# A decoder trunk on one core: the triangular inversion ahead of the GLA steps, on three engines

### Which function is being tuned?

```python
# RWKV-7: 4 heads x 64, step by step; the kernel does it in chunks of 64 tokens
sa = einsum('bhvk,bhk->bhv', state, a_t)
state = state * w_t[:, :, None, :] + sa[..., None] * b_t[:, :, None, :] + v_t[..., None] * k_t[:, :, None, :]
out_t = einsum('bhvk,bhk->bhv', state, r_t)
...
# GLA: 6 heads x 64, chunks of 64 tokens
q_in = q * jnp.exp(b)
k_in = k * jnp.exp(-b)
k_end = k * jnp.exp(b_last[:, :, None] - b)
att = jnp.where(causal, jnp.einsum('bnihk,bnjhk->bnhij', q_in, k_in), 0.0)
o_intra = jnp.einsum('bnhij,bnjhv->bnihv', att, v)
# o_inter: q_in times the state before the chunk; state = state * decay + k_end^T v
o = (o_intra + o_inter); o = o * rsqrt(mean(o * o) + eps) * norm_g; o = o * silu(og)
```

### Which lines change?

Only order changes. On TensorE, the turning of the GLA keys and the GLA products come one level of the inversion later, the fifth product comes ahead of the first GLA step, and the last two GLA steps, the GLA output within the chunks and its norm are spread between the solves and the pairwise products. ScalarE and VectorE follow: the copy of the second product stands ahead of the GLA exponentials, the copies of the solves ahead of the GLA squares and of the GLA norm, the second and third update ahead of the GLA work, and two memsets stand ahead of level 0.

```diff
--- before.py
+++ after.py
@@ -1102,28 +1102,28 @@
                 invert_product(l, 1)
                 invert_update(l, 1)
                 invert_product(l, 2)
-                gla_token_major(l)
                 invert_update(l, 2)
                 invert_product(l, 3)
-                gla_pairwise(l)
+                gla_token_major(l)
                 invert_update(l, 3)
                 invert_product(l, 4)
+                gla_pairwise(l)
                 invert_update(l, 4)
+                invert_product(l, 5)
                 gla_scan(l, 0)
-                invert_product(l, 5)
+                invert_update(l, 5)
                 gla_scan(l, 1)
-                invert_update(l, 5)
-                gla_scan(l, 2)
                 pe.wait_ge(S("y_updated"), l * 10 + 10)
                 pairwise(l, 1, None, Kt, At)
+                gla_scan(l, 2)
+                rwkv_solve_nv(l)
                 gla_scan(l, 3)
-                gla_inside(l)
-                rwkv_solve_nv(l)
                 pe.wait_ge(S("scan_inputs"), 4 * l + 4)
                 pairwise(l, 2, None, Bt, ym)
+                gla_inside(l)
                 pairwise(l, 3, None, Kt, ym)
+                rwkv_solve_c(l)
                 gla_norm(l)
-                rwkv_solve_c(l)
                 rwkv_scan(l)
                 group_norm(l)
                 out_block(l, 6)
@@ -1338,31 +1338,32 @@
 
                 take_values(5)
                 take_product(1)
+                take_product(2)
                 act.wait_ge(S("gcs_ready"), l + 1)
                 a(gE[:, :], gU[:, :], ACT.Exp, scale=1.0 / 16)
                 a(gEi[:, :], gU[:, :], ACT.Exp, scale=-1.0 / 16).then_inc(S("gdecay_ready"), 1)
-                take_product(2)
+                take_product(3)
                 act.wait_ge(S("ktok_done"), l + 1)
                 for t in range(NT):
                     last = a(ktok[:, t, :], bank[6 + t][:, 0:384], ACT.Copy)
                 last.then_inc(S("ktok_taken"), 1)
-                for lev in range(3, 6):
+                for lev in range(4, 6):
                     take_product(lev)
+                act.wait_ge(S("nv_done"), l + 1)
+                a(flat(nv), bank[4][:, :], ACT.Copy).then_inc(S("nv_taken"), 1)
+                act.wait_ge(S("wt_done"), l + 1)
+                a(flat(wt), bank[5][:, :], ACT.Copy).then_inc(S("wt_taken"), 1)
                 act.wait_ge(S("go_done"), l + 1)
                 a(gS[:, 0:512], bank[0][:, :], ACT.Copy)
                 a(gS[:, 512:768], bank[1][:, 0:T], ACT.Copy)
                 a(gU[:, 0:512], bank[0][:, :], ACT.Square)
                 a(gU[:, 512:768], bank[1][:, 0:T], ACT.Square).then_inc(S("go_squared"), 1)
-                act.wait_ge(S("nv_done"), l + 1)
-                a(flat(nv), bank[4][:, :], ACT.Copy).then_inc(S("nv_taken"), 1)
-                act.wait_ge(S("wt_done"), l + 1)
-                a(flat(wt), bank[5][:, :], ACT.Copy).then_inc(S("wt_taken"), 1)
+                act.wait_ge(S("c_done"), l + 1)
+                a(flat(c0), bank[4][:, :], ACT.Copy).then_inc(S("c_taken"), 1)
                 act.wait_ge(S("gvar_done"), l + 1)
                 a(gE[:, 0:512], bank[6][:, :], ACT.Ln, scale=1.0 / HD, bias=epsr[:, 0:1])
                 link(a(gE[:, 512:768], bank[7][:, 0:T], ACT.Ln, scale=1.0 / HD, bias=epsr[:, 0:1]))
                 a(gE[:, :], gE[:, :], ACT.Exp, scale=-0.5).then_inc(S("gstd_ready"), 1)
-                act.wait_ge(S("c_done"), l + 1)
-                a(flat(c0), bank[4][:, :], ACT.Copy).then_inc(S("c_taken"), 1)
                 a(og[:, :, :].rearrange("p a t -> p (a t)"), og[:, :, :].rearrange("p a t -> p (a t)"), ACT.Silu)\
                     .then_inc(S("og_ready"), 1)
                 use_ln_exp()
@@ -1725,6 +1726,8 @@
                     soft_scale(h)
                     if h < 4:
                         soft_max(h + 2)
+                v.memset(gst[:, :, :], 0.0)
+                v.memset(qkf[:, 0:12 * CH], 0.0)
 
                 for g in range(2):
                     dve.wait_ge(S("pair_done"), l * 8 + g + 1)
@@ -1781,24 +1784,21 @@
                         .then_inc(S("gstate_ready"), 1)
 
                 update_inverse(1)
+                update_inverse(2)
                 dve.wait_ge(S("gdecay_ready"), l + 1)
                 q3 = gqk[:, 0:3, :].rearrange("p a t -> p (a t)")
                 k3 = gqk[:, 3:6, :].rearrange("p a t -> p (a t)")
                 tt(k3, k3, gEi[:, :], ALU.mult)
                 stt(q3, q3, 0.125, gE[:, :], ALU.mult, ALU.mult).then_inc(S("gk_ready"), 1)
-                v.memset(gst[:, :, :], 0.0)
-                v.memset(qkf[:, 0:12 * CH], 0.0)
                 v.tensor_copy(lgc[:, :, :], gE[:, :].rearrange("p (a t) -> p a t", a=GP)[:, :, CH - 1::CH])\
                     .then_inc(S("gstate_ready"), 1)
                 dve.wait_ge(S("gstate_ready"), l * (NCH + 1) + 1)
-                update_inverse(2)
+                update_inverse(3)
                 take_gla_pairs()
-                update_inverse(3)
                 update_inverse(4)
                 gla_state(0)
+                update_inverse(5)
                 gla_state(1)
-                update_inverse(5)
-                gla_state(2)
 
                 for n, (dst, mask) in ((1, (MT, "strict")), (2, (T1, "incl")), (3, (X, "incl"))):
                     for g in range(2):
@@ -1808,8 +1808,8 @@
                         b = bank[2 + g][:, 0:4 * CH].rearrange("p (m c) -> p m c", m=4)
                         tt(dst[:, g, :, :], b, C(mask, CH).unsqueeze(1).to_broadcast(m4), ALU.mult)\
                             .then_inc(S("pair_taken"), 1)
-                    if n == 1:
-                        gla_state(3)
+                    if n < 3:
+                        gla_state(n + 1)
 
                 def gla_output():
```

### What did one profiled run look like?

One profiled execution on the slowest core, in us unless ns is written; L12 is line 12 of the kernel. 1 busy time (PEld: TensorE's weight loads), 2 busy tenths in 40 slices (PEclk: granted clock), 3 DMA queues, 4 the chain that ended last, 5 costly groups with the idle time before them and its releaser, 6 DMA issues.

```text
span 1708.2 us, 31028 instructions
## 1 busy us (share of the span) xinstructions
PE 1635.7 (96%) x12676; PEld 1467.4 (86%) x12676; DVE 1238.0 (72%) x1788; ACT 1005.0 (59%) x1586; POOL 19.9 (1%) x25
## 2 busy tenths in 40 slices
PE   5997979999899899999999999999999999999997
PEld 5877869999877777899999998999999999998996
DVE  5735245555465433798988988988998988988996
ACT  4533233334444321677767777777777777777775
POOL 0002000000000200000000000000000000000000
PEclk9998789999999989899999999999999999999999
DMA  6421023445343103599999999999999999999992
GB/s 235 174 106 39 18 94 132 178 179 183 142 161 111 63 2 131 211 373 367 358 349 334 362 355 361 354 351 339 364 359 370 352 337 352 353 362 360 354 359 98
DMA packets 40964, 430.67 MB, mean 252 GB/s; under 512 B 4944, under 2 KB 5072, under 8 KB 6016
## 3 DMA queue, kind: packets, MB, share of 16 engines
q1 hardware_dynamic: 40784, 428.66, 66.9%
q0 software_dynamic: 48, 0.13, 0.1%
HBM read 427.72 MB, written 1.05 MB: 251 GB/s over the span
## 4 chain that ended last, share of the span: by engine, by line
PE 93%; DVE 4%; ACT 1%; issue 1%; DMA 0%; SPq 0%; DVEq 0%; ACTq 0%
PE bank L984 37%; PE bank L998 18%; PE bank L856 8%; PE bank L479 7%; PE bank L867 4%; PE bank L792 3%; PE bank L466 2%; PE bank L1053 1%; PE bank L964 1%; PE bank L1035 1%; PE bank L443 1%; PE bank L512 1%; PE bank L765 1%; DVE ring_low L1593 1%; PE bank L684 0%
## 5 line engine op out<-in xcount | busy, mean ns | idle before, releaser
L984 PE MATMUL bank<-w_high,x_low 128*96 128x256 f32 x1792 | 503.0, 281 | 0.0
L984 PE MATMUL bank<-w_high,x_high 128*96 128x256 f32 x1792 | 502.2, 280 | 0.0
L1993 DVE TENSOR_TENSOR ring_low<-ring,w_high 128x1024 fp32r<-128x1024 f32 x256 | 301.3, 1217 | 26.6 <-ACT w_high L1446 25.7
L984 PEld LDWEIGHTS bank<-w_high,x_high 128*96 128x96 f32 x1792 | 291.2, 163 | 15.9 <-issue 0.2
L984 PEld LDWEIGHTS bank<-w_high,x_low 128*96 128x96 f32 x1792 | 290.9, 162 | 0.0
L984 PE MATMUL bank<-ring_low,x_high 128*96 128x256 f32 x1024 | 288.7, 282 | 0.0
L1446 ACT ACTIVATE w_high<-ring 128x1024 fp32r<-128x1024 f32 x256 | 256.2, 1054 | 0.1
L1993 DVE TENSOR_TENSOR lent_low<-lent,w_high 128x1024 fp32r<-128x1024 f32 x192 | 225.5, 1214 | 9.2 <-ACT w_high L1446 9.2
L984 PE MATMUL bank<-lent_low,x_high 128*96 128x256 f32 x768 | 215.7, 281 | 0.0
L1446 ACT ACTIVATE w_high<-lent 128x1024 fp32r<-128x1024 f32 x192 | 192.4, 1056 | 0.0
L984 PEld LDWEIGHTS bank<-ring_low,x_high 128*96 128x96 f32 x1024 | 166.5, 163 | 8.7
(11 more groups left out here) (327 smaller groups left out, 2958.5 us busy)
## 6 DMA issues: line engine op xcount, KB each, us to landing
ring<-in_moe SPq DMA_DIRECT2D x128, 1536.0 KB, 8.6
lent<-in_moe SPq DMA_DIRECT2D x96, 1536.0 KB, 8.5
ring<-in_ffn SPq DMA_DIRECT2D x22, 1536.0 KB, 6.6
ring<-in_w_in SPq DMA_DIRECT2D x18, 1536.0 KB, 6.4
ring<-in_w_out SPq DMA_DIRECT2D x4, 1536.0 KB, 6.2
ring<-in_w_out SPq DMA_DIRECT2D x2, 1024.0 KB, 4.8
ring<-in_w_in SPq DMA_DIRECT2D x2, 576.0 KB, 3.8
cst<-in_const SPq DMA_DIRECT2D x1, 1136.5 KB, 8.7
```

The costliest lines, as they stand in the source:

```text
L984: last = mm(bank[4 + par][0:CAP, 0:2 * P], x_parts[e // 2 % 2][x][:, 4 * q + k, e % 2, :], w[y], start=(q + k + x + y == 0), stop=(q == 1 ...
L1993: tt(half(low_slot(c % MRING), q), half(slot(c % MRING), q), w_high[:, c % 2, q, :], ALU.subtract).then_inc(S("low_ready"), 1)
```

### What were the times without the change?

| what | value |
|---|---|
| median of three runs | 1707.47 us (1704.73 to 1709.92) |
| the profiled execution's own time, and its span | 1709.96 us, 1708.2 us |
| TensorE (PE) busy | 1635.7 us, 96% |
| VectorE (DVE) busy | 1238.0 us, 72% |
| ScalarE (ACT) busy | 1005.0 us, 59% |
| GpSimd (POOL) busy | 19.9 us, 1% |
| share of the chain that ended last | PE 93%, DVE 4%, ACT 1%, issue 1% |
| granted clock, 140 to 160, 160 to 180, 180 to 200 us (layer 0) | 0.83, 0.73, 0.68 |
| granted clock, 580 to 600, 600 to 620, 620 to 640 us (layer 1) | 0.83, 0.74, 0.91 |

### Faster or slower?

| | before | after |
|---|---|---|
| median | 1707.76 us (1704.73 to 1709.92, 4 runs) | 1696.18 us (1694.97 to 1696.57, 4 runs) |
| profiled execution, span | 1708.2 us | 1693.1 us |
| TensorE busy | 1635.7 us | 1626.8 us |
| TensorE idle (span less busy) | 72.5 us | 66.3 us |

What follows compares the result with a forecast made beforehand. TensorE's own queue was taken to bound the stretch between attention heads and RWKV scan. Shorter waits (5.5 us) plus clock (2.5 us) gave 8 us less: 1699.5 us, range 1691.5 to 1706.5.

Steps and rivals of the forecast that it cites:

- What removes a wait: Between attention heads and RWKV scan: shorter TensorE waits save 2.7 us per layer, 5.5 us for both.
- The copy's wait ahead of the scan: Before the RWKV scan: the 1.47 us after the last product go, as the copy now precedes the GLA norm.
- The wait for the decayed keys: In the inversion: TensorE's 2.41 us wait stays, moving behind the third product because the keys come about as much later.
- three waits for a GLA state: At the GLA steps, each near 0.76 us: other products fill about two, saving 1.3 us more per layer.
- The clock: 6 us at half clock from 610 us: denser work may avoid it in one layer of two, 2.5 us more.
- The feared rival: Late keys delay level three; half clock covers levels three and four, 3 us more per layer: 1713 us; chance slower 0.09.

Runs made afterwards that it cites:

- The first half alone: Kernel before, with inversion levels up to the fourth update ahead of GLA keys, products and two memsets, the rest from the first GLA step unchanged: 1705.43 us, ratio 0.9985.
- The second half alone: Kernel before, with the changed order only from the first GLA step on, levels, keys and products ahead of it unchanged: 1697.58 us, ratio 0.9941.

### Why was the forecast right in direction and range, and which of its terms was wrong?

The kernel took 1696.18 us where 1699.5 us was forecast (range 1691.5 to 1706.5). The gain was 11.6 us, the sum gave 8.

**The main cause.** TensorE idles less ahead of dense work, and so keeps its full clock there. Of the 15.1 us between the profiled executions 6.2 are idle time and 8.9 are the same 12,676 products running faster. (These two executions lie further apart than the medians do.) The largest single part is one pair: with only the solve's last product and its copy placed ahead of the GLA norm in the kernel before, the time fell from 1707.96 to 1700.59 us; with only that pair put back in the new kernel it rose from 1696.18 to 1702.31 us. And it works mostly through the clock: with that wait left as long as it was, and filled with two products that nobody reads, the kernel before took 1701.95 us, against 1708.29 us. Over eight traces of two layers each, the first output block behind the scan's first step took 3.65 us in all eight layers where that wait was gone or filled, and 5.03 to 5.34 us in seven of the eight where TensorE waited there 0.74 to 1.47 us.

**What removes a wait.** Right in total, and partly by luck. The sum had 5.5 us less idle time; between the first pairwise product and the scan it was 5.2 us, 2.15 in layer 0 and 3.08 in layer 1. The parts were off. The copy's wait ahead of the scan went as forecast, but the sum had 1.47 us in each layer, and in layer 0 it was 0.79 us. The wait for the decayed keys was said to stay and shrank from 2.4 to 1.5 us. Of three waits for a GLA state two were said to go; one did (2.4 us down to 1.7), because VectorE starts each state only when TensorE's step is done and takes three instructions of 0.56 us for it, and the products placed in between take only 0.97 to 1.15 us. The sum also had 1.3 us a layer for two such waits of 0.76 us, which are 1.5 us. The waits of the products on the inversion's updates rose from 0.9 to 1.2 us.

**The clock.** This term failed: mis-sized and misplaced. It had 2.5 us, from the half-clock stretch behind the GLA steps, which denser work might avoid in one layer of two. That stretch was not avoided in either. The forecast also took it as 6 us long, from one row of layer 1. Half-clock time in the profiled executions, in windows of 0.5 us, from the first pairwise product of each layer on, to 230 us in layer 0 and 715 us in layer 1 (us, rounded to 0.5):

| half clock | before, layer 0 / 1 | after, layer 0 / 1 |
|---|---|---|
| behind the turned keys | 7 / 7 | 0 / 0 |
| behind the GLA steps | 20.5 / 10 | 17 / 17 |
| at the scan's first output block | 3.5 / 3.5 | 0 / 0 |
| behind the scan | 3.5 / 3.5 | 0 / 3.5 |
| where the experts are chosen | - / 13.5 | - / 7 |

Behind the turned keys six transposes took 1.54 us before and take 0.87 after. But in layer 1 the longer drop behind the GLA steps takes that back: from the first pairwise product to the scan TensorE is busy 44.4 us, where it was 43.8 before, and only the waits make this stretch shorter. At the scan's first output block 5.34 us of work became 3.65 in each layer. In the part where the experts are chosen, which nobody touched, the drop is shorter, and from the last output blocks of layer 1 to the end the kernel took 2.3 us less. The sum had priced the wait ahead of the scan as its own length; it was the start of a drop that cost another 1.7 us in each layer.

The Trainium skill, page "TensorE: Matmul & The Clock Gate", section "What's actually happening", says that the throttled clock is the default and activity releases it, and that there are two levels, 1.2 and 2.4 GHz. The trace agrees on the two levels: windows read 0.50 or 1.00, with values between only where one changes. It agrees in part on activity: filled waits kept 1.00, but after the change layer 1 ran 15 us at 0.50 to 0.52 with TensorE busy 2.94 to 3.00 of every 3 us.

**The feared rival**, late keys with levels three and four at half clock, did not come about: all of that ran at 1.00.

**What each half gave.** The first half alone took 1705.43 us (1699.21 to 1709.41), 2.5 us less: it kept the clock behind the keys, but in its trace the drop behind the GLA steps lasts 20 us in layer 0 and 17 in layer 1, and the one at the first output block stays. The second half alone took 1697.58 us, 10.4 us less. The parts do not add up: filling the wait for the keys gave 7.3 us in the kernel before, though the first half, which also keeps the clock there, gave 2.5. In the trace with that wait filled, of one of its faster executions, the drop behind the GLA steps lasts 7 us in each layer. Why the later drops fall so differently in these two is open, as is whether the first half adds anything to the second (1.4 us, within the intervals).

### What carries over to other kernels?

Price a short TensorE wait by what runs behind it: if dense work follows, look at the granted clock of the next rows, since the drop can cost more than the wait. Look at several executions and at each repeat of the same code, since the drops vary between them: one profile against one profile can show gains that no edit made. To tell the two apart, fill the wait with products that nobody reads: the gain that appears without any wait being shorter is the clock's. When a result several engines wait for stands in a queue behind work with slack, as a copy behind square roots here, put the copy first.

### What was not expected of the hardware?

- A wait of 1.47 us, in a window with 1.57 us busy of 3, is followed by a granted clock of 0.65 in the next one; with the wait filled it stays at 1.00. A wait of 0.82 us was followed by 0.52 in the kernel with the first half of the change alone. The length of the wait alone does not decide: with the earlier wait for the keys filled, layer 0 had 1.47 us of wait in a window with 1.53 us busy, and the clock stayed at 1.00; and after the change a window with 1.41 us busy, around a wait of 1.49 us for the keys, is followed by 1.00.
- The same code has drops of different length. Behind the GLA steps, before, it was 21 us in layer 0 and 10 us in layer 1.
- A full queue does not by itself bring the clock back: after, layer 1 ran five windows at 0.50 to 0.52 with TensorE busy 2.94 to 3.00 of 3 us.
- The spread goes with the clock. The kernel before ran from 1704.61 us (mean clock 0.974) to 1712.86 us (0.966), and the first half alone from 1699.21 us (0.978) to 1709.41 us (0.969). The kernel after spread over 1.6 us.
- The same page of the Trainium skill, section "What's actually happening", says that one kernel shows different numbers of slow products from run to run. The executions of the kernel before agree in that: they lie up to 8.3 us apart, at mean clocks from 0.966 to 0.974.
